# Two convolution chunks added up in a PSUM bank, queries spread by DMA, key sums moved

### What is the reference?

```python
q, k, v, u = project(h, w_in[l], q_norm_g[l], k_norm_g[l], pos_p)   # q, k normed and rotated; u = a * sigmoid(gt)
att = diff_finish(prompt_attention(q, k, v, lam), subln_g[l], lam_init)
u_ext = jnp.pad(u, ((0, 0), (CONV_BUF, 0), (0, 0)))
cnv = conv_branch(u_ext, conv_w[l], conv_b[l], conv_ln_g[l], conv_ln_b[l])  # depthwise, 31 taps, 512 channels, then layernorm, silu
xp = xp + jnp.concatenate([att, cnv], axis=-1) @ w_out[l]
xp = xp + hier_moe(...)                                             # 16 experts
# sampled tokens: the same, with keys and values of 4 cached pages of 128 for each of 8 sequences
k_past = cache_k[l, page_table].reshape(DB, past, N_SUB, HEAD_DIM)
att = diff_finish(diff_attend(q, k_all, v_all, pos_s, kpos_s, lam), subln_g[l], lam_init)
```

### What does the change do?

- Chunks 2 and 3 are convolved one after the other, unrolled; the running sum stays in PSUM bank 7, and the last tap writes it to SBUF.
- The sampled queries are written to DRAM once (`q_out`) and read back by DMA, one row to all 128 partitions (`query`); the matmuls and copies of `spread` and `replicate` fall away.
- The key sums, on VectorE as before, come in pairs: 0 and 1 behind the norm of tile 1, 2 and 3 behind that of tile 2, 4 and 5 behind the last tap; 6 and 7 stay in attention. `prod_read` becomes one semaphore for each buffer.

```diff
@@ SyncE: queries beside the pages
+                sp.wait_ge(q_out, l * 16 + 16)
+                sp.sem_inc(tick, 1)
+
+                def query(b, half):
+                    sp.dma_start(q_rep[:, half, :], q_scr[bass.ds(b, 1)].to_broadcast([P, AW])).then_inc(q_in[half], 16)
+
+                for half in range(2):
+                    query(half, half)
                 with sp.Fori(1, 4) as g:
                     for half in range(2):
                         sp.wait_ge(k_used, l * 8 + g * 2 + (half - 1))
                         sp.sem_inc(tick, 1)
+                        query(g * 2 + half, half)
                         for j in range(4):
                             page(cache_k, half * 4 + j, g * 8 + (half * 4 + j))
...
@@ TensorE
-                def spread(b):
...
-                    pe.matmul(bank[7][:, :], ident[32:32 + DEC, 32 + b:33 + b].to_broadcast([DEC, P]), q_smp,
-                              start=True, stop=True).then_inc(rep_ps, 1)
...
                 for i in range(2, TILES):
-                    qkv(i, range(KC // 2))
-                    spread(2 * i - 3)
-                    qkv(i, range(KC // 2, KC))
+                    qkv(i)
                     if i == 2:
                         pe.wait_ge(ut_ok, l + 1)
                     if i == TILES - 1:
                         means()
-                    spread(2 * i - 2)
                     turn_qk(i - 1)
                 variances()
-                spread(7)
                 turn_qk(TILES - 1)
...
@@ ScalarE
+                    if i == 0:
+                        act.dma_start(q_scr, qk_rows[0:DEC, 0, 0, :]).then_inc(q_out, 16)
...
-                def replicate(b):
-                    act.wait_ge(rep_ps, l * DEC + b + 1)
-                    if b >= 2:
-                        act.wait_ge(k_used, l * DEC + b - 1)
-                    act.activation(q_rep[:, b % 2, :], bank[7][:, :], ACT.Copy).then_inc(rep_ok, 1)
...
@@ GpSimd
-                        pool.wait_ge(rep_ok, l * DEC + g * 2 + (half + 1))
-                        pool.wait_ge(prod_read, l * DEC + g * 2 + (half + 1))
+                        pool.wait_ge(q_in[half], l * 64 + g * 16 + 16)
+                        pool.wait_ge(prod_read[half], l * 4 + g + 1)
...
@@ VectorE
-                def convolve_two(c, first, last):
-
-                    v.drain()
-                    if first == 0:
-                        for k in (c, c + 1):
-                            v.tensor_scalar(conv[:, k, 0:SEQ], u_t[:, k, 0:SEQ], conv_w[:, k, 0:1],
-                                            vec[:, CB + k:CB + k + 1], ALU.mult, ALU.add)
+                def convolve_in_bank(c, first, last):
+
+                    acc = bank[7][:, :]
+                    v.drain()
+                    for w in range(first, last):
+                        src = u_t[:, c, w:w + SEQ]
+                        if w == 0:
+                            v.tensor_scalar(acc, src, conv_w[:, c, 0:1], vec[:, CB + c:CB + c + 1], ALU.mult, ALU.add)
+                        else:
+                            dst = conv[:, c, 0:SEQ] if w == TAPS - 1 else acc
+                            v.scalar_tensor_tensor(dst, src, conv_w[:, c, w:w + 1], acc, ALU.mult, ALU.add)
                         v.drain()
-                    with v.Fori(first, last) as g:
-                        for i in range(PAIR_STEP):
-                            w = g * PAIR_STEP + (i + 1)
-                            for k in (c, c + 1):
-                                v.scalar_tensor_tensor(conv[:, k, 0:SEQ], u_t[:, k, bass.ds(w, SEQ)],
-                                                       conv_w[:, k, bass.ds(w, 1)], conv[:, k, 0:SEQ], ALU.mult, ALU.add)
-                            v.drain()
...
                 rows_norm(0)
-                v.tensor_copy(q_smp, qk_rows[0:DEC, 0, 0, :]).then_inc(q_smp_ok, 1)
-
...
-                convolve_two(2, 0, 1)
+                convolve_in_bank(2, 0, 21)
                 rows_norm(1)
-                convolve_two(2, 1, 2)
-                rows_norm(2)
                 score_sums(0)
                 score_sums(1)
-                convolve_two(2, 2, 3)
-                v.drain().then_inc(conv_ok, 1)
-                rows_norm(3)
+                convolve_in_bank(2, 21, TAPS)
+                convolve_in_bank(3, 0, 11)
+                rows_norm(2)
                 score_sums(2)
                 score_sums(3)
+                convolve_in_bank(3, 11, TAPS)
+                v.drain().then_inc(conv_ok, 1)
+                score_sums(4)
+                score_sums(5)
+                rows_norm(3)
                 centre()
                 rows_norm(4)
-                score_sums(4)
-                score_sums(5)
                 inverse_of_conv()
```

More of the change, by code:

```diff
@@ L45 @@
 TAPS_STEP = 15
-PAIR_STEP = 10
 CH = 4
@@ L262, in hybrid_step @@
         qk_flat = qk_t[:, :, :, :].rearrange("p a h n -> p (a h n)")
+        q_scr = nc.dram_tensor("q_scr", (DEC, AW), F32, kind="Internal").ap()
         xe = qk_flat[:, 0:2 * D].rearrange("p (s n) -> p s n", s=2)
@@ L284, in hybrid_step @@
         su_rows = w_last[:, 0:2 * AW].rearrange("p (s n) -> p s n", s=2)
-        q_smp = v_rows[32:32 + DEC, SAMPLE, :]
         sc_dec = sb("sc_dec", [P, PAGES, DEC * SUBS])
@@ L381, in hybrid_step @@
         k_out = [sem("k_out0"), sem("k_out1")]
-        q_smp_ok = sem("q_smp_ok")
+        q_out = sem("q_out")
         qkt_ps = sem("qkt_ps")
         qkt_ok = sem("qkt_ok")
-        rep_ps = sem("rep_ps")
-        rep_ok = sem("rep_ok")
-        prod_read = sem("prod_read")
+        q_in = [sem("q_in0"), sem("q_in1")]
+        prod_read = [sem("prod_read0"), sem("prod_read1")]
         s_ps = sem("s_ps")
@@ L573, in _ @@
                         page(cache_v, half * 4 + j, half * 4 + j)
-                sp.wait_ge(prod_read, l * 8 + 10)
+                for half in range(2):
+                    sp.wait_ge(prod_read[half], l * 4 + 5)
                 sp.sem_inc(tick, 1)
@@ L738, in qkv @@
                     if i == TILES - 1:
-                        pe.wait_ge(rep_ok, l * DEC + 6)
-                        mm = pe.matmul(bank[7][0:1, 0:1], ones[:, 0:1], ones[:, 0:1], start=True, stop=True)
+                        pe.wait_ge(qkt_ok, l * SAMPLE + 2)
+                        mm = pe.matmul(bank[6][0:1, 0:1], ones[:, 0:1], ones[:, 0:1], start=True, stop=True)
                     mm.then_inc(qkv_ps, 1)
@@ L773, in _ @@
                 qkv(1)
-                spread(0)
                 turn_u()
@@ L859, in sampled_scores @@
                     pe.wait_ge(dec_in, l + 1)
+                    pe.wait_ge(prod_read[0], l * 4 + 5)
                     pe.sem_inc(tick, 1)
@@ L888, in sampled_values @@
                     mm.then_inc(v_used, 1)
-                pe.wait_ge(rep_ok, l * DEC + DEC)
                 scores(0)
@@ L1223, in squares @@
                     root(rs[0:n, 0:16], ss[0:n, 0:16], 1.0 / HD, n).then_inc(qsq_ok, 1)
+                    act.wait_ge(qsq_ok, l * TILES + i + 1)
                     act.wait_ge(v_ok, l * TILES + i + 1)
@@ L1251, in _ @@
                 squares(1)
-                replicate(0)
                 rows_of_u()
-                replicate(1)
                 def squares_of_conv():
@@ L1265, in _ @@
                         squares_of_conv()
-                    replicate(2 * i - 2)
                     keys_out(i - 1)
-                    if i < 4:
-                        replicate(2 * i - 1)
                 act.wait_ge(var_ps, l + 1)
@@ L1273, in _ @@
                     .then_inc(std_ok, 1)
-                replicate(7)
                 keys_out(TILES - 1)
@@ L1491, in _ @@
             v.wait_ge(start_in, 16)
-            v.sem_inc(prod_read, 2)
+            for half in range(2):
+                v.sem_inc(prod_read[half], 1)
             v.memset(u_t[:, :, 0:BUF], 0.0)
@@ L1598, in rows_norm @@
                     v.drain()
+                    if i == 2:
+                        v.wait_ge(q_out, l * 16 + 16)
                     if i >= 2:
@@ L1651, in score_sums @@
                                                qk_prod[:, b % 2, g, :].rearrange("p (h d) -> p h d", d=HD), AX, ALU.add)
-                    last.then_inc(prod_read, 1)
+                    last.then_inc(prod_read[b % 2], 1)
                 v.wait_ge(state_in, l * 16 * N_STATE_DMAS + 16 * N_STATE_DMAS)
```

### What does the profiler show before the change?

The page is one execution under the profiler, slowest core; times in us unless marked ns, Lnnn a source line. Parts: engine busy times, 40 slices in busy tenths (PEclk is TensorE's granted clock), DMA queues, the critical chain, the costliest instruction groups (busy, mean ns, idle before and its releaser), DMA issues.

```text
span 1478.5 us, 14974 instructions
## 1 busy us (share of the span) xinstructions
PE 1292.9 (87%) x4622; PEld 608.7 (41%) x4622; DVE 629.9 (43%) x1268; ACT 230.2 (16%) x738; POOL 152.7 (10%) x79
## 2 busy tenths in 40 slices
PE   4999986899589999999568999767994899999993
PEld 3444444445344444444143444444452344444441
DVE  4669996641561110111047699966326510111100
ACT  2011333321100000000010222333211000000000
POOL 0002231000000111100100022400000001101001
PEclk9999996799789999999869999878996899999997
DMA  9501233474285999999870022325824759999973
GB/s 297 217 1 52 94 97 114 116 289 180 102 316 177 342 386 372 392 385 314 261 252 0 1 80 86 103 89 145 342 112 140 268 195 378 387 371 378 383 260 94
DMA packets 102123, 316.78 MB, mean 214 GB/s; under 512 B 10552, under 2 KB 11122, under 8 KB 101980
## 3 DMA queue, kind: packets, MB, share of 16 engines
q1 hardware_dynamic: 88576, 276.91, 50.5%
q0 software_dynamic: 8000, 24.26, 7.2%
q10 hardware_dynamic: 5468, 14.64, 2.6%
HBM read 292.75 MB, written 31.74 MB: 219 GB/s over the span
## 4 chain that ended last, share of the span: by engine, by line
PE 59%; DVE 22%; DVEq 8%; issue 4%; DMA 4%; SPq 1%; ACT 0%; POOLq 0%; POOL 0%; ACTq 0%
PE pair L1041 14%; PE pair L1068 11%; PE bank L1041 11%; PE pair L947 8%; DVE conv L1572 5%; PE pair L691 4%; PE bank L651 4%; DVEq L1590 4%; DVE conv L1588 3%; DVE ring L1472 2%; DMA x_rows<-qk_t,rows_g 2%; DVE sc_dec L1650 2%; DVE u_t L1472 1%; PE pair L820 1%; PE pair L823 1%
## 5 line engine op out<-in xcount | busy, mean ns | idle before, releaser
L1041 PE MATMUL pair<-ring,probs 128*128 128x512 f32 (+1 forms) x384 | 162.1, 608 | 1.9 <-DVE probs L1472 1.9
L1472 DVE TENSOR_TENSOR probs<-bank,vec_g 128x512 f32<-128x512 f32 x52 | 33.5, 686 | 303.0 <-PE bank L651 303.0
L1041 PE MATMUL bank<-ring,probs 128*128 128x512 f32 (+1 forms) x352 | 145.5, 607 | 0.0
L732 PE MATMUL pair<-ring,feat 128*128 128x512 f32 (+1 forms) x320 | 135.2, 595 | 1.6 <-ACT v_rows L1214 1.6
L1068 PE MATMUL pair<-ring,v_rows 128*128 128x512 f32 (+1 forms) x320 | 126.9, 594 | 1.9 <-DVE qk_t L2037 1.9
L691 PE MATMUL pair<-feat,ring 128*128 128x512 f32 x256 | 119.6, 630 | 8.9 <-DVE u_t L1472 8.0
L1406 POOL TENSOR_TENSOR w_last<-x 128x2048 f32<-128x2048 f32 x16 | 74.0, 4641 | 376.4 <-ACT x L1247 271.0
L1588 DVE SCALAR_TENSOR_TENSOR conv<-u_t,conv_w,conv 128x512 f32<-128x512 f32 x120 | 105.7, 922 | 5.1 <-issue 0.8
L1433 POOL DMA_INDIRECT x_rows<-qk_t,rows_g x32 | 49.6, 1551 | 509.6 <-DVE qk_t L2037 461.1
L1572 DVE SCALAR_TENSOR_TENSOR conv<-u_t,conv_w,conv 128x512 f32<-128x512 f32 x120 | 90.2, 752 | 17.2 <-issue 13.2
L2037 DVE TENSOR_SCALAR qk_t<-pair,gate 128x512 f32<-128x512 f32 x26 | 19.5, 751 | 168.5 <-PE pair L1074 90.8
(11 more groups left out here) (275 smaller groups left out, 1538.5 us busy)
## 6 DMA issues: line engine op xcount, KB each, us to landing
ring<-in_w_gate SPq DMA_DIRECT2D x24, 2048.0 KB, 20.8
ring<-in_w_up SPq DMA_DIRECT2D x22, 2048.0 KB, 22.0
ring<-in_w_down SPq DMA_DIRECT2D x20, 2048.0 KB, 11.5
ring<-in_w_in SPq DMA_DIRECT2D x10, 2048.0 KB, 14.2
x<-in_cache_k SPq DMA_DIRECT2D x64, 256.0 KB, 2.9
x<-in_cache_v SPq DMA_DIRECT2D x64, 256.0 KB, 2.9
feat<-in_w_down SPq DMA_DIRECT2D x8, 2048.0 KB, 20.9
w_last<-in_w_gate SPq DMA_DIRECT2D x6, 2048.0 KB, 16.1
```

The lines of the kernel that those rows point to most:

```text
L732: mm = pe.matmul(dst[j][rows_at(t, j), :], feat[:, k, cols(t)], ring[:, j, k * AW:(k + 1) * AW], start=(k == 0), stop=(k == KC - 1))
L1041: mm = pe.matmul(bank[2 + 2 * b + j][rows, :], xe_t[:, b, k, rows], slots[s][:, k * F:(k + 1) * F], start=(k == 0), stop=(k == KC - 1))
L1472: return v.tensor_tensor(out, in0, in1, op)
```

### How long did it take before?

| | |
|---|---|
| median of 3 runs | 1486.24 us (1483.92 to 1492.84) |
| profiled execution | 1480.33 us, span 1478.5 us |
| granted TensorE clock, mean | 0.921 |
| busy: TensorE / VectorE / ScalarE / GpSimd | 1292.9 / 629.9 / 230.2 / 152.7 us |
| chain that ended last, shares | PE 59%, DVE 22%, DVEq 8%, issue 4%, DMA 4% |
| convolution, chained loop (L1572) | 120 instructions, 90.2 us busy, 752 ns each |
| convolution, alternating loop (L1588) | 120 instructions, 105.7 us busy, 922 ns each |
| products of keys and queries (L1406, GpSimd) | 16 instructions, 74.0 us, 4641 ns each |

### Faster or slower?

Change in run time: -0.85%.

| | before | after |
|---|---|---|
| median of the timed executions | 1486.24 us (1483.92 to 1492.84) | 1474.79 us (1474.50 to 1475.81) |
| profiled execution, span | 1480.33 us, 1478.5 us | 1474.54 us, 1472.7 us |
| granted TensorE clock, mean | 0.921 | 0.916 |
| busy: TensorE / VectorE / ScalarE / GpSimd | 1292.9 / 629.9 / 230.2 / 152.7 us | 1282.1 / 611.1 / 221.1 / 151.5 us |
| chain that ended last | PE 59%, DVE 22%, DVEq 8% | PE 61%, DVE 24%, DVEq 5% |

The ratio is 0.9915, with a 95% interval of 0.989 to 0.994. The prediction had 1479 us and a range of 1467 to 1489. The medians differ by 11.45 us, the two traced executions by 5.8 us: the trace of the kernel before comes from one of its faster executions.

A forecast was written before the change was run, and what follows sets the result against it. VectorE was taken to pace each layer: 10.4 us of holding less 4.5 us for chained taps ends its convolution about 6 us earlier, of which 3.5 us a layer survives, thus 7 of 1486.24: 1479 us, range 1467 to 1489.

The forecast's parts named there:

- The holding: Convolution of chunks 2 and 3: VectorE instructions with two SBUF tensor operands wait for GpSimd products; 10.4 us a layer should go.
- The price of a PSUM tap: Taps of chunks 2 and 3: a PSUM tap costs the chained SBUF tap's 0.82 us; 60 taps lose 4.5 us.
- The slower PSUM tap of 0.95 us: Strongest way to the other side: PSUM-to-PSUM taps add 8 us a layer, giving 1495 us; slower by over 1%: chance 0.05.
- What reached attention from the convolution: Between convolution and attention: little of about 6 us arrives; means start 1 to 2 us earlier, gain 1 to 5 us a layer.
- The step that failed: End of the sum, at attention's start: likeliest gain 3.5 us a layer, with no term for attention itself.
- Moving the queries to DMA: TensorE: removing seven or eight spreads of 1.1 us helps only where TensorE was last.
- What the sum left out: Norm's multiply of two SBUF tensors, read as held at 3.94 us; the sum counted only the taps' 4.25 + 6.18 us.

### Why was the prediction right in time and partly wrong in place?

**The holding.** The prediction read the kernel before so that a VectorE instruction with two SBUF tensor operands waits while GpSimd multiplies pages. That is shown: with the running sum put back into SBUF and nothing else changed, taps of up to 5.08 us came back, the taps of chunks 2 and 3 took 69.5 us instead of 49.3 in the first layer, and the kernel took 1514.51 us instead of 1474.79. The Trainium skill's page "SBUF — State Buffer", section "SBUF: two separate sides", says that VectorE, for an instruction with two SBUF inputs, and GpSimd take a shared pair of ports exclusively for a whole instruction. The trace agrees: taps with both operands in SBUF lasted 4.84 and 4.85 us beneath products of 4.76 us on average, while the key sums, which read one SBUF tensor, kept their pace (4.83 to 4.84 us for a pair whose second half runs beneath a product, 2.45 us for a single one with no product running).

**The price of a PSUM tap.** The prediction took the price of the chained SBUF tap, 0.82 us, as an estimate; 0.83 us was measured, and the instruction itself takes 755 ns into the bank against 751 ns in SBUF. The slower PSUM tap of 0.95 us, which would have turned the outcome, did not come. The three loops of one layer took 19.07 + 14.82 + 21.00 = 54.9 us before and 49.3 after: 5.6 us less, where about 6 were forecast. The Trainium skill's page "VectorE: DVE Perf Modes", section "The TRN2 errata — SBUF-src ops pay a fixed extra latency per instruction", has 58 fixed cycles for SBUF to SBUF and 120 for PSUM to SBUF, by which an estimate would be (120 - 58)/0.96 GHz = 65 ns more for a PSUM source; its row does not say what holds for one operand of each kind. The last tap, from PSUM and SBUF into SBUF, took 747 ns, no more than the SBUF tap, and the measurement decides.

**What reached attention from the convolution.** The forecast was that little would, since sums 4 and 5 now stand ahead of the norm that frees a bank for the means, and products 6 and 7 fall on that norm. All of this was seen: counted from the sampled tokens' gate product the means started only 1.08 and 1.04 us earlier, where 1 to 2 were forecast; the norm's multiply took 5.91 us instead of 1.29, TensorE idled 3.76 us ahead of the means, which took 5.37 us instead of 3.70, and VectorE waited 5.64 us for the root of the variances. The stretch from that gate product to the first softmax reduction became 1.03 and 0.38 us shorter, at and below the lower end of the 1 to 5 us a layer that were forecast. With the two sums moved behind the norms the same stretch was 8.2 and 7.3 us shorter than in the changed kernel, attention 5.8 and 4.1 us longer, and the kernel took 1466.93 us: in all the new place of these two sums costs 7.9 us.

**The step that failed.** The sum of the prediction ended at attention's start: it put its 3.5 us a layer ahead of attention and had no term for attention itself. In the traced pair most of the gain is there: 3.65 and 1.83 us, against 1.03 and 0.38 us ahead of it. Before, products 6 and 7 ran into attention's start and the first softmax multiply-add was held (1.84 us instead of 0.35); after, they end ahead of it. Two kernels that differ only in the place of sums 4 and 5, so that these products run in attention in one and ahead of it in the other, differ in attention by 3.15 and 3.98 us. Not all of that is the products: a second trace of the kernel before had an attention of 86.33 us in the first layer instead of 88.26, at a granted clock of 0.80 instead of 0.73. Over all the traces, at a like clock, the products cost about 1.7 to 2.0 us a layer; so about half of the 3.65 us goes with the clock of that one trace. The stretches and attention of both layers give 6.9 us together, and the rest of the span gave 1.1 of it back: the traced gain of 5.8 us is near the forecast 7 partly by luck, as less than forecast came ahead of attention and attention, which it had put at nothing, made up for it.

**Moving the queries to DMA.** The forecast gave it little, and alone it changed nothing: 1488.75 us beside 1487.54, ratio 1.0016 (0.9994 to 1.0037).

**The main cause.** The kernel became faster since the taps of chunks 2 and 3 read one operand from SBUF and the running sum from PSUM, so that GpSimd's products no longer hold them. VectorE's busy time between the gate product and the first softmax reduction fell from 115.1 to 107.2 us a layer; with the running sum in SBUF and the same order of sums the kernel takes 39.7 us more. Of what is gained there, the new place of sums 4 and 5 loses a part again: with these two sums where the kernel before has them, the changed kernel took 1466.93 us, 20.6 us below the kernel before timed beside it (1487.54 us).

**What the sum left out.** The prediction read a held norm multiply (3.94 us) but counted taps alone. In the first layer two such multiplies became free (3.94 and 3.88 us to 1.29 each), and the one of tile 3 was caught (1.29 to 5.91): 5.2 us gained and 4.6 lost.

**What stays open.** The traced executions differ by 5.8 us, the medians by 11.45. The kernel before varies: 13 further executions on one chip lay between 1479.5 us (granted clock 0.923) and 1493.23 us (0.912), the changed kernel's five between 1474.50 and 1475.81. Both traces of the kernel before have a clock of 0.921 or more. So about half of the difference of the medians is not in the traced pair; it goes with a lower TensorE clock in other executions of the kernel before. No trace here shows such an execution. The nearest is that of the kernel before with the queries by DMA alone (1487.26 us, clock 0.911): its attention took 89.39 and 89.05 us, 3.1 and 2.8 us more than in the second trace of the kernel before, its convolution stretch 0.5 us more. That points at attention, but what makes the clock fall there in one execution and not in another is not shown. Nor was the running sum in PSUM tried with all key sums in their old places.

### What carries over to other kernels?

Where GpSimd works on SBUF for microseconds at a time, let the VectorE loops that run beside it read one operand from PSUM; an accumulation is the natural one to put there. After such a change, look at what the helper engine's freed work now falls on, and where the reductions that release it stand: an instruction that gates another engine (here the norm that frees a bank) should go ahead of one that gates nothing soon. Continue the sum past the end of the changed stretch, since the next stage may gain or lose more than the stage itself. And look at a second trace of the same kernel before a difference of 2 us in one stage is put down to the change.

### What did the runs show of the hardware?

- A multiply-add of 128x512 f32 that reads its running sum from PSUM and writes it there costs VectorE the same as one in SBUF: 755 against 751 ns, 0.83 us with the wait for its result.
- The first tap of a chunk, which has one tensor operand and reads SBUF alone, is dearer into the bank: 0.81 us against 0.55 us into SBUF.
- VectorE and GpSimd take turns, one instruction each, when both want SBUF in this way: in the kernel with its sum in SBUF, two taps beneath the first pair of products last 4.84 and 4.85 us instead of 0.75, and that pair itself takes 9.82 us where it takes 9.01 beside taps in the bank. The loop that was running when the first product began lost 8.1 us (24.63 - 16.51), one that began beneath a running product 6.0 us (22.47 - 16.5).
- Attention ran 2.5 to 2.8 us longer a layer at a granted TensorE clock of 0.70 to 0.75 than at 0.78 to 0.80, with products beside it or without (seven traces, the table above).
